# Another order of VectorE and ScalarE work at the entry of the two MLPs

**Profile.** One profiled execution on the slowest core, in us unless ns is written; L12 is line 12 of the kernel. 1 busy time (PEld: TensorE's weight loads), 2 busy tenths in 40 slices (PEclk: granted clock), 3 DMA queues, 4 the chain that ended last, 5 costly groups with the idle time before them and its releaser, 6 DMA issues.

```text
span 3067.1 us, 35191 instructions
## 1 busy us (share of the span) xinstructions
PE 2963.2 (97%) x13886; PEld 2313.6 (75%) x13896; DVE 2143.5 (70%) x3303; ACT 1242.6 (41%) x2121; POOL 89.7 (3%) x70
## 2 busy tenths in 40 slices
PE   8999989999999999999899999999999999999998
PEld 7885567778888888877777778888888786666666
DVE  7746866687777777689864787777777734566675
ACT  4214642432222222378832522222223516776652
POOL 0003420000000000000000000000000000000000
PEclk9999999999999999999999999999999999999999
DMA  4430024111111112211130111111112131000213
GB/s 154 117 93 8 1 97 152 41 55 49 48 55 55 49 48 60 98 49 38 49 139 29 35 55 52 51 50 56 55 48 62 49 123 35 21 21 21 97 49 116
DMA packets 72804, 190.47 MB, mean 62 GB/s; under 512 B 8320, under 2 KB 8704, under 8 KB 72512
## 3 DMA queue, kind: packets, MB, share of 16 engines
q1 hardware_dynamic: 72640, 188.23, 19.2%
HBM read 172.20 MB, written 14.68 MB: 61 GB/s over the span
## 4 chain that ended last, share of the span: by engine, by line
PE 75%; DVE 12%; ACT 10%; issue 2%; POOL 0%; DMA 0%; DVEq 0%; SPq 0%; ACTq 0%; POOLq 0%
PE PS L1458 42%; PE PS L279 20%; PE PS L334 4%; DVE sm L876 2%; ACT p L894 1%; PE PS L855 1%; DVE p L2099 1%; PE PS L841 1%; PE PS L2735 1%; PE PS L2752 1%; PE PS L867 1%; PE PS L2726 1%; PE PS L1060 1%; DVE p L241 1%; ACT p L233 1%
## 5 line engine op out<-in xcount | busy, mean ns | idle before, releaser
L1458 PE MATMUL PS<-p 128*128 128x512 f32 x5760 | 1318.7, 391 | 13.4 <-DVE p L1369 7.7
L1458 PEld LDWEIGHTS PS<-p 128*128 128x128 f32 x5760 | 1083.5, 188 | 246.8 <-ACT p L1363 8.5
L279 PE MATMUL PS<-p 128*128 128x512 f32 (+1 forms) x4560 | 1067.5, 392 | 37.2 <-DVE p L443 9.1
L279 PEld LDWEIGHTS PS<-p 128*128 128x128 f32 x4560 | 844.4, 190 | 249.3 <-issue 39.6
L1655 DVE TENSOR_TENSOR p<-p,PS 128x512 f32<-128x512 f32 x480 | 327.7, 683 | 63.0 <-PE PS L1458 49.9
L241 DVE TENSOR_TENSOR p<-p 128x1024 fp32r<-128x1024 f32 x138 | 163.9, 1191 | 147.5 <-ACT p L233 147.2
L1267 DVE TENSOR_TENSOR p<-p 128x512 fp32r<-128x512 f32 x224 | 154.2, 688 | 113.0 <-ACT p L1261 112.2
L1595 ACT ACTIVATE p<-p 128x512 fp32r<-128x512 f32 x128 | 80.2, 628 | 344.5 <-DVE p L1644 327.9
L1261 ACT ACTIVATE p<-p 128x512 fp32r<-128x512 f32 x224 | 140.1, 625 | 185.3 <-PE PS L1458 160.2
L233 ACT ACTIVATE p<-p 128x1024 fp32r<-128x1024 f32 x138 | 141.1, 1029 | 166.4 <-PE PS L279 101.9
L894 ACT ACTIVATE p<-PS,sm 128x256 f32<-128x256 f32 (+2 forms) x256 | 127.7, 508 | 176.3 <-DVE sm L882 93.2
(11 more groups left out here) (234 smaller groups left out, 2663.9 us busy)
## 6 DMA issues: line engine op xcount, KB each, us to landing
p<-in_in_dram SPq DMA_DIRECT2D x72, 512.0 KB, 3.6
p<-in_up_dram SPq DMA_DIRECT2D x128, 256.0 KB, 2.6
p<-in_dn_dram SPq DMA_DIRECT2D x128, 256.0 KB, 2.6
p<-in_out_dram SPq DMA_DIRECT2D x42, 512.0 KB, 3.5
p<-in_ada_dram SPq DMA_DIRECT2D x24, 512.0 KB, 3.6
p<-in_x_dram SPq DMA_DIRECT2D x16, 512.0 KB, 7.9
p<-in_kv_dram SPq DMA_DIRECT2D x16, 512.0 KB, 3.5
spill_dram<-p SPq DMA_DIRECT2D x16, 512.0 KB, 4.0
```

The source lines that it names most:

```text
L279: ins = e.matmul(ps[:, c:c + m], weights(b, j, wi), x[:, c:c + m], start=first and i == 0, stop=end and i == 2)
L1458: ins = e.matmul(PS[:, bank, :], w[:, wi, :], x[:, xi, :], start=start and i == 0, stop=stop and i == 2, skip_group_check=open_)
```

**Timings so far.**

- time, median of 3 (range): 3068.92 us (3063.34 to 3071.63)
- profiled execution, its own time: 3068.92 us
- its span: 3067.1 us
- TensorE matmul busy: 2963.2 us (97%)
- VectorE busy: 2143.5 us (70%)
- ScalarE busy: 1242.6 us (41%)
- matmuls of the MLPs (line 1458): 1318.7 us, 5760 of them, 13.4 us idle before them
- share of the chain that ended last: PE 75%, VectorE 12%, ScalarE 10%

**Computes.**

```python
def rms_norm(x, g):
    xf = x.astype(jnp.float32)
    y = xf * lax.rsqrt(jnp.mean(xf * xf, axis=-1, keepdims=True) + EPS) * g.astype(jnp.float32)
    return y.astype(x.dtype)

def squared_relu_mlp(h, w_up, w_down):
    return jnp.square(jax.nn.relu(h @ w_up)) @ w_down

# first_block, for each of two layers l (mixed: attention or a recurrent mixer; mo: attention to a memory)
x = x + jnp.concatenate([mixed, mo], axis=-1) @ w_out[l]
x = x + squared_relu_mlp(rms_norm(x, mlp_norm[l]), w_up[l], w_down[l])
```

**Change tried.** In `dve_out_rest` the ring's low parts, and the combinations S1, S3, S2 of the weights, go from the even blocks (i = 2, 4, 6) to the end of the odd blocks ahead (i = 1, 3, 5); in even blocks the low part of operand 5 of the block before, the sum of squares and the split of a projection weight block go ahead of `dve_part`. In `act_mlp` ring entry 5 goes behind the norm's root, and `act_first_sum` of pair 1 and ring entry 10 go behind three hidden parts and two down weights. VectorE's list for the first two pairs is put in an order that fits. No arithmetic is added or left out.

```diff
@@ dve_out_rest, n < 4 @@
                     if k:
                         dve_part_lo(V, e, l, 1, k - 1)
                         dve_part_lo(V, e, l, 2, k - 1)
-                    if k == 1:
                         dve_part_lo(V, e, l, 5, k - 1)
+                        dve_sum(V, e, ("x", l), i - 1, *SQX)
+                    block_lo(V, e)
                     dve_part(V, e, l, 5, k)
                     dve_part_lo(V, e, l, 0, k)
-                    if k > 1:
-                        dve_part_lo(V, e, l, 5, k - 1)
-                    if k:
-                        dve_ring(V, e, l, k - 1)
-                        dve_sum(V, e, ("x", l), i - 1, *SQX)
-                    if k == 2:
-                        dve_made(V, e, l, 0, "S1")
-                        dve_made(V, e, l, 0, "S3")
-                        dve_made(V, e, l, 0, "S2")
-                    block_lo(V, e)
                 else:
                     if k < 3:
                         dve_sum(V, e, ("x", l), i - 1, *SQX)
                     dve_part(V, e, l, 2, k)
                     dve_part(V, e, l, 1, k)
                     dve_part_lo(V, e, l, 3, k)
+                if i in (1, 3, 5):
+                    dve_ring(V, e, l, i // 2)
+                if i == 3:
+                    dve_made(V, e, l, 0, "S1")
+                    dve_made(V, e, l, 0, "S3")
+                    dve_made(V, e, l, 0, "S2")
@@ act_mlp @@
-            act_ring(A, e, l, 5)
             ...
             act_root(A, e, tag, y, t, M)
-            for i in (6, 7, 8, 9):
+            for i in (5, 6, 7, 8):
                 act_ring(A, e, l, i)
-            act_first_sum(A, e, l, 1)
             act_up(A, e, l, 0, "11")
-            act_ring(A, e, l, 10)
+            act_ring(A, e, l, 9)
             act_up(A, e, l, 0, "21")
             act_down(A, e, l, 0, 0)
-            act_ring(A, e, l, 11)
             act_up(A, e, l, 0, "22")
             act_down(A, e, l, 0, 1)
+            act_first_sum(A, e, l, 1)
+            act_ring(A, e, l, 10)
+            act_ring(A, e, l, 11)
+            act_down(A, e, l, 0, 2)
             act_ring(A, e, l, 12)
-            act_down(A, e, l, 0, 2)
@@ dve_first_pairs @@
             for k in range(4):
                 dve_part_lo(V, e, l, 4, k)
-            dve_part_lo(V, e, l, 5, 3)
             dve_s2(V, e, l, 0)
             ring(5)
+            dve_part_lo(V, e, l, 5, 3)
             for k in range(4):
                 dve_part_lo(V, e, l, 6, k)
             ring(6)
@@ dve_first_pairs, further down @@
             ring(9)
-            dve_t(V, e, l, 0, "12")
             dve_up_lo(V, e, l, 0, "11")
             dve_q(V, e, l, 0, "21")
             dve_r(V, e, l, 0, "22")
+            dve_down(V, e, l, 0, 0)
+            dve_up_lo(V, e, l, 0, "21")
+            dve_q(V, e, l, 0, "22")
             ring(10)
             dve_made(V, e, l, 1, "S4")
-            dve_up_lo(V, e, l, 0, "21")
-            dve_q(V, e, l, 0, "22")
-            dve_down(V, e, l, 0, 0)
+            dve_t(V, e, l, 0, "12")
+            dve_down(V, e, l, 0, 1)
             dve_r(V, e, l, 0, "12")
             ring(11)
-            dve_down(V, e, l, 0, 1)
             dve_q(V, e, l, 0, "12")
             dve_up_lo(V, e, l, 0, "22")
+            dve_down(V, e, l, 0, 2)
             ring(12)
-            dve_down(V, e, l, 0, 2)
             dve_up_lo(V, e, l, 0, "12")
             dve_down(V, e, l, 0, 3)
```

**Predicted.** TensorE is busy nearly throughout; at an MLP's entry the order of VectorE's list sets the time. 4 + 2 + 3.5, about 9.5 us a layer, 19 us for two, plus about 1 us of clock: 3089 us, range 3072 to 3104.

**After the run.** The edit cost 0.66% of the run time.

The changed kernel takes 3088.7 us (median of 4 runs, 3087.69 to 3089.64) against 3067.76 us before (median of 4 runs): ratio 1.0066, 95% interval 1.0054 to 1.0079. It is slower by about 20 us.

A forecast was written before the change was run, and what follows sets the result against it.

The forecast's parts named there:

- three late operands: At each MLP's entry: projection's end 4 us, norm's root 2 us, product 3 of pair 1 3.5 us; 19 us for two layers.
- The ring waits at the projection's end: End of the projection: ring low parts hold VectorE's list some 1.9 us, three times; last add about 4 us later.
- The saving of 0.8 us: Even blocks at the projection's end: the new order hides some 0.8 us of waiting for ScalarE in each.
- and TensorE with it: End of the projection: TensorE comes later along with the last add, about 4 us.
- The term of 4 us for a layer: End of the projection: last add and TensorE about 4 us later, counted as 4 us for each layer.
- The root: Norm's root: ring entry 5 behind it, five operands' low parts queue on VectorE; product 0 of pair 1 about 2 us later.
- Product 3 of pair 1: Ring entry 10 some 4 us later against about 2 us of slack: new wait of 2.5 to 4.5 us, summed as 3.5.
- The clock: Behind TensorE's new gaps: clock granted at 0.50 (1.2 GHz) after a wait may cost about 1 us in all.
- The other side: Projection's end: ScalarE's copies early enough, 3.85 us wait and low clock vanish, about 3057 us; faster by over 0.3% had 0.08.

**Why the prediction was right on the time, and where its terms were off.**

**Main cause.** The change makes VectorE and ScalarE wait for each other in orders that bring three things late to TensorE, in both MLPs: a low part of the last row blocks (wait 6.3 us instead of 3.8 us), product 6 of pair 0 behind ring entry 5 (2.7 us instead of 0.9 us), and product 3 of pair 1 behind ring entry 10 (4.1 us, where it did not wait before). Only product 0 of pair 1, which needs the norm's root, waits less, 0.3 instead of 1.8 us. In all, TensorE stands idle 13.5 us longer ahead of the MLPs' matmuls (26.9 against 13.4 us), and these matmuls are busy 5.1 us longer (1323.8 against 1318.7 us), with a granted clock of 0.50 to 0.72 behind the long waits. Each part made alone slows the kernel: ratio 1.0018 (1.0006 to 1.0030) for the new order at the projection's end, 1.0022 (1.0013 to 1.0032) for ring entry 5, 1.0038 (1.0025 to 1.0051) for the late ring entry 10 with the copy of product 0. Their sum is 0.78%, the whole change is 0.66% with an interval of 0.54% to 0.79%.

**The time.** Forecast was 3089 us, slower by 20 us: 19 us for three late operands in two layers and 1 us for the clock. Measured were 3088.7 us. The total fits better than its terms do, and that is in part luck: 13.5 us came as waits and 5.1 us as slower matmuls, so the operands were put too late and the clock too cheap, and the two errors offset each other.

**The ring waits at the projection's end: mechanism right, size off.** The prediction held that a ring's low part at the end of an odd block holds VectorE's list some 1.9 us, three times, that the new order saves some 0.8 us of waiting for ScalarE in each even block, that the last add comes 4 us later, and TensorE with it. The holds are 2.10, 1.84 and 1.84 us, the first where the list waited 1.22 us for the projection before. That makes 4.56 us, and the last add moved from 3.80 to 8.31 us behind the MLP's first product, 4.5 us. The saving of 0.8 us does not show: in the trace of before VectorE waits for ScalarE so in the first block alone (0.79 us), where the time saved goes into a longer wait for the projection (1.62 instead of 0.75 us), and in none of the three even blocks from which the ring's parts went. With the ring's low parts and S1 to S3 put back in the even blocks, the rest of that new order kept and all else as before the change, the last add is at 3.58 us and the time at a ratio of 1.0009 (1.0000 to 1.0019), so the place of these parts is the cause.

The step that failed is "and TensorE with it": the sum of squares (its first matmul, line 373) begins 16.77 us behind the first product instead of 14.64 us, 2.1 us later, and 3.2 us later in the second MLP (17.12 against 13.88 us). TensorE now stops after 9 matmuls, 12 earlier than before, and the clock is at 0.50 when it resumes (612.88 us). Those 12 run, nearly all at this clock, while VectorE finishes the low part at which TensorE stopped before, so there is no second wait; and from 617.00 us on the clock is at 1.00, where before the last 15 matmuls took 6.03 us at 0.50 and 0.66. The term of 4 us for a layer is 2.1 to 3.2 us.

**The root: right.** About 2 us were forecast for ring entry 5 behind the root. Moved alone, it makes product 6 of pair 0 wait 2.71 us instead of 0.87 us and starts product 0 of pair 1 by 2.0 us later. At the first add of a down projection, further down, 2.05 us of that is left in the second MLP, but only 0.9 us in the first, where the matmuls from product 0 on ran at 0.79 before and now at 1.00. The interval of this kernel's ratio begins at 4.0 us, where the two entries show 3 us and its trace from the first product on 4.2 us; what lies between stays open.

**Product 3 of pair 1: wait in the range, its cost too small.** A wait of 2.5 to 4.5 us was forecast, 3.5 us in the sum. It is 4.15 us in the changed kernel, and 2.54 us with only the copy of product 0 and ring entry 10 moved. In both, product 3 starts 12.59 us behind product 0; with only these two moved, TensorE spent 1.6 us more of that at work, on 36 matmuls in 10.05 us instead of 8.44 us. With this part alone the first add of a down projection comes 4.4 and 4.3 us later, about 1.8 us more than the wait. In the first MLP that follows the wait, with a granted clock of 0.67 over 5.15 us. In the second MLP the clock behind the wait was 1.00; the low clock lay ahead of it, 0.63 over 4.56 us, and shortened the wait but not the delay.

The cause within it: with the copy and ring entry 10 put back on ScalarE, right behind ring entry 9, the wait falls from 4.15 to 1.87 us; with the copy alone put back it is still 3.74 us. So the ring entry ends the wait, and 2.3 us of it come from its place on ScalarE. The 1.9 us left lie in VectorE's list, where a down weight, a hidden low part and a square were put ahead of the ring's low part and one addition (`dve_t`) behind it: about 1.2 us for two instructions more, and about 0.6 us of waiting for ScalarE's copy of ring entry 9. This last split is read from the trace; no run takes it apart.

**The clock: too small.** About 1 us was added for both layers; the MLPs' matmuls took 5.1 us longer. Behind the 4.15 us wait the granted clock was 0.69 over 5.25 us, behind the 6.34 us wait 0.50 over 4.12 us, and product 6, behind its 2.69 us, took 4.57 us for 12 matmuls at 0.64, where before it took 3.01 us at 1.00: that alone is 1.6 us. This is the lower of the two levels, 1.2 GHz, for all or part of each stretch. The Trainium skill, page "TensorE: Matmul & The Clock Gate", "Part 1: The HAM clock gate", tells of the same two levels and says that how busy TensorE has been recently decides between them; the trace agrees, with 0.50 at 612.88 us behind an idle TensorE and 1.00 from 642.16 us, behind a wait of 0.26 us. The clock did not fall behind every wait: before, a wait of 0.87 us ahead of product 6 was followed by 1.00.

**The other side.** The prediction's strongest rival was that ScalarE's copies come early enough, the wait of 3.85 us vanishes and the time is 3057 us. They do not: the ring's low part waited 1.84 us and more for each copy, and TensorE's wait grew to 6.3 us.

**What to carry to other kernels.**

An engine's list is a queue: an instruction put ahead of its producer's time charges its wait to all that stands behind it. Before moving one, read from the trace when its producer ends, and put work that is ready ahead of it; here the sums of squares and the splits of projection weights, alone in that place, left the time within 0.2% (ratio 1.0000 to 1.0019), while ring parts and copies moved across a chain of two engines cost 1 to 4 us each in an MLP's entry. The 1.84 us for which VectorE stood behind one copy went to all that followed in its list. The Trainium skill, page "TensorE: Matmul & The Clock Gate" ("Architectural detail: the array is 16× 32×32, not 1× 128×128"), says that ScalarE and VectorE are strict FIFO; the trace agrees, with these 1.84 us.

A wait of TensorE costs more than its length where the clock falls behind it (here 5.1 us of slower matmuls beside 13.5 us of waits), and it is shorter where TensorE runs at the low clock ahead of it (2.54 instead of 4.15 us for an operand that came equally late). So do not add up waits alone: read the total at a point further down.

**What the runs showed of the hardware.**

Not expected was how short an idle time was followed by the low clock. With only ring entry 10 and the copy of product 0 moved, the first MLP had 0.64 over 4.74 us behind a wait of 1.82 us, and 36 matmuls took 10.05 us there, where the changed kernel, behind 0.26 us, took 8.44 us. The kernel before shows both: behind a wait of 1.82 us in the first MLP it had 28 matmuls in 8.00 us at 0.79, behind the same wait in the second it had 48 in 11.13 us, which is the full pace (8.44 / 36 = 0.23 us each). One wait of one length thus costs 0 or about 1.6 us more. Nor does a longer one always bring the low clock: in the second MLP of the kernel with ring entry 10 and the copy moved, the clock was 0.63 behind a wait of 1.85 us, and 1.00 behind the next, of 2.56 us.
